# Weight blocks kept in device memory as bf16 by the first pass and loaded from there by the later ones

### What does this kernel compute?

```python
def _layer(x, ...):
    m, ... = _mixer(_rmsnorm(x, norm_mix_pre[l]), ...)        # w_in, w_lru_o, w_attn_o, w_out
    x = x + _rmsnorm(m, norm_mix_post[l])
    f, ffn_state = _conv_ffn(_rmsnorm(x, norm_ffn_pre[l]), ffn_prev, w_up[l], ..., w_down[l])
    x = x + _rmsnorm(f, norm_ffn_post[l])

def _conv_ffn(h, prev, w_up, conv_w, conv_b, w_down):
    u = h @ w_up                                              # 1024 x 8192
    u, conv_state = _causal_dwconv(u, prev, conv_w, conv_b)
    val, gate = jnp.split(u, 2, axis=-1)
    return (jax.nn.gelu(gate, approximate=True) * val) @ w_down, conv_state
```

### Which lines change?

The first pass stores each block, once it is in its slot, from there to a tensor `wcache` in device memory (78 blocks, 1 MB each). The store of block n - 3 is issued by GpSimd just ahead of the load of block n. In the first pass a slot is loaded again only after its store has ended. The 234 block loads of the later passes read `wcache` in bf16 in place of the f32 weights.

```diff
+    wcache = nc.dram_tensor("wcache", [DEPTH * 39, 128, 4096], BF16).ap()
...
+    w_kept = [sg.sig("w_kept%d" % i, 16) for i in range(NSLOT)]
...
+        NKEPT = len(blocks) // NPASS
...
                 if n >= NSLOT:
                     pool.wait_ge(banks.filled.at("blk", *blocks[n - NSLOT]))
+                if NKEPT > n - 3 >= 0:
+                    old = n - 3
+                    pool.wait_ge(w_in[old % NSLOT].at(*blocks[old]))
+                    e.dma_start(out=wcache[old], in_=wslots[old % NSLOT][:]).then_inc(w_kept[old % NSLOT].tick(*blocks[old]), 16)
+                if NKEPT > n - NSLOT >= 0:
+                    pool.wait_ge(w_kept[n % NSLOT].at(*blocks[n - NSLOT]))
+                if n >= NKEPT:
+                    pool.wait_ge(w_kept[n % NKEPT % NSLOT].at(*blocks[n % NKEPT]))
                 for half in range(2):
-                    e.dma_start(out=wslots[n % NSLOT][:, half * 2048:(half + 1) * 2048],
-                                in_=src[l * per + i][:, half * 2048:(half + 1) * 2048]).then_inc(w_in[n % NSLOT].tick(*key), 16)
+                    cols = slice(half * 2048, (half + 1) * 2048)
+                    e.dma_start(out=wslots[n % NSLOT][:, cols], in_=wcache[n % NKEPT][:, cols] if n >= NKEPT else src[l * per + i][:, cols]).then_inc(
+                        w_in[n % NSLOT].tick(*key), 16)
```

### What did one profiled run look like?

How to read it: one execution, slowest core, us unless ns; L and a number is a source line. 1 busy time by engine, 2 the same in 40 slices (tenths; PEclk the granted TensorE clock), 3 DMA queues, 4 the chain that set the end, 5 groups by cost and what they waited for, 6 DMA issues and landing times.

```text
span 4114.7 us, 57807 instructions; the slowest of 8 cores (4107.8 to 4114.7 us)
## 1 busy us (share of the span) xinstructions
PE 2885.2 (70%) x15302; PEld 1356.6 (33%) x15302; DVE 2039.3 (50%) x3903; ACT 2161.6 (53%) x4567; POOL 887.6 (22%) x2042
## 2 busy tenths in 40 slices
PE   6167878248786558982898568972897478872896
PEld 3033434124443223431344223431343133321343
DVE  1543761543672345816383445726392446626392
ACT  3473652564572564726473555637383556537382
POOL 1010220011121002710162013600171013500171
PEclk9568888658788769985899669985898679985898
DMA  7306455326366316970669227960678236850674
GB/s 144 62 26 110 79 98 97 69 45 103 55 103 131 64 20 114 146 120 11 103 111 162 56 36 114 148 102 11 103 126 161 44 52 113 147 93 11 103 128 88
DMA packets 114469, 371.44 MB, mean 90 GB/s; under 512 B 14232, under 2 KB 29160, under 8 KB 113640
## 3 DMA queue, kind: packets, MB, share of 16 engines
q0 software_dynamic: 94816, 330.41, 48.8%
q1 hardware_dynamic: 19336, 37.33, 3.3%
HBM read 685.83 MB, written 20.35 MB: 172 GB/s over the span
## 4 chain that ended last, share of the span: by engine, by line
PE 45%; DVE 22%; issue 15%; ACT 11%; DMA 3%; POOL 2%; DVEq 1%; SPq 1%; ACTq 0%; POOLq 0%
PE ps L395 26%; PE ps L580 6%; PE ps L590 6%; DVE xc L995 4%; DVE cvg L1201 3%; DVE A L1189 2%; PE ps L448 2%; DVE mbuf L964 2%; ACT Sbuf L694 2%; DVE cvv L1201 2%; PE ps L472 2%; PE ps L387 1%; DVE cvs L1215 1%; DVE xc L1022 1%; PE ps L404 1%
## 5 line engine op out<-in xcount | busy, mean ns | idle before, releaser
L395 PE MATMUL ps<-h,wslot 128*128 128x512 bf16 (+1 forms) x5536 | 1213.2, 379 | 47.5 <-DVE h L954 31.3
L395 PEld LDWEIGHTS ps<-h,wslot 128*128 128x128 bf16 x5536 | 528.6, 100 | 724.3 <-issue 145.4
L395 PE MATMUL ps<-A,wslot 128*128 128x512 bf16 (+1 forms) x2560 | 474.7, 349 | 27.9 <-DVE A L1189 27.9
L1201 DVE SCALAR_TENSOR_TENSOR cvv<-Uv,smalls,cvv 128x512 f32<-128x512 f32 x512 | 383.6, 749 | 104.8 <-ACT cvv L888 61.4
L1201 DVE SCALAR_TENSOR_TENSOR cvg<-Ug,smalls,cvg 128x512 f32<-128x512 f32 x512 | 383.2, 748 | 35.8 <-ACT cvg L888 7.9
L964 DVE TENSOR_TENSOR mbuf<-mbuf,rstd 128x512 f32<-128x512 f32 (+1 forms) x128 | 89.9, 702 | 610.1 <-ACT rstd L677 610.1
L546 PE MATMUL ps<-xcb,gatesw 128*128 128x512 bf16 (+1 forms) x160 | 66.4, 537 | 372.5 <-ACT xcb L758 372.5
L395 PEld LDWEIGHTS ps<-A,wslot 128*128 128x128 bf16 x2560 | 220.5, 100 | 281.1 <-issue 48.5
L917 ACT ACTIVATE sq<-ps 128x512 bf16<-128x512 f32 (+1 forms) x160 | 83.6, 523 | 416.1 <-PE ps L395 416.1
L448 PE MATMUL ps<-identb,Pn 128*128 128x128 bf16 (+1 forms) x624 | 110.1, 263 | 255.1 <-ACT Pn L701 246.5
L580 PE MATMUL ps<-h,wslot 128*128 128x512 bf16 (+1 forms) x1280 | 265.4, 352 | 0.0
(11 more groups left out here) (159 smaller groups left out, 4375.6 us busy)
## 6 DMA issues: line engine op xcount, KB each, us to landing
wslot<-wup_r POOLq DMA_DIRECT2D x256, 512.0 KB, 12.7
wslot<-win_r POOLq DMA_DIRECT2D x144, 512.0 KB, 9.1
wslot<-wdn_r POOLq DMA_DIRECT2D x128, 512.0 KB, 12.7
wslot<-wlo_r POOLq DMA_DIRECT2D x32, 512.0 KB, 8.2
wslot<-wao_r POOLq DMA_DIRECT2D x32, 512.0 KB, 12.9
wslot<-wout_r POOLq DMA_DIRECT2D x32, 512.0 KB, 11.8
tokx<-xp SPq DMA_DIRECT2D x4, 2048.0 KB, 19.2
yp<-tok SPq DMA_DIRECT2D x4, 2048.0 KB, 7.6
```

What stands on the lines that cost most here:

```text
L395: r = e.matmul(t[:, 0:n], wv[:, k, col:col + 128], src[:, k, c0:c0 + n], start=(k == 0), stop=(k == nk - 1))
L1201: e.scalar_tensor_tensor(out=cb, in0=U[s][ci][:, 62 + k:62 + k + TP], scalar=taps(l, k, jj), in1=cb, op0=ALU.mult, op1=ALU.add).then_inc(t ...
```

### What were the times without the change?

| | before |
|---|---|
| time, median of 3 runs | 4142.93 us (4132.48 to 4243.73) |
| profiled execution, its own time | 4116.33 us |
| span of its slowest core | 4114.7 us |
| TensorE busy | 2885.2 us, 70% |
| VectorE, ScalarE busy | 50%, 53% |
| GpSimd busy | 22% |
| DMA queue of the weight loads | 330.41 MB, 48.8% of 16 engines' span |
| all reads of device memory | 685.83 MB, 172 GB/s over the span |
| all writes of device memory | 20.35 MB |

### What happened to the run time?

The kernel now needs 1.3% more time.

The kernel became slower. It takes 4191.45 and 4193.61 us; the ratio to the kernel before is 1.0132, 95% interval 1.0101 to 1.0163, so about 55 us more. The profiled execution of the kernel before was faster, with 4116.33 us, than the others that the ratio goes by, 4132.48 to 4142.93 us, so that the two profiled ones differ by 75 us.

What follows compares the result with a forecast made beforehand. Weight loads were taken to hardly bound the kernel; GpSimd waits for TensorE, and TensorE's long waits are for ScalarE and VectorE. Sum: 4142.9 - 5 + 9 = 4147 us, range 4120 to 4185.

Steps and rivals of the forecast that it cites:

- Cheaper loads can return at most 7.9 us: Later passes: loads run up to five blocks ahead and TensorE waits for one only 11 times, 7.9 us in all.
- TensorE's 87 us of 100 stayed: Down projection, DMA share 0.93: the share was expected to fall, and nothing with it.
- The first pass 5 to 15 us slower: First pass: 78 added stores push back some transfers and add GpSimd issues and short waits; 5 to 15 us slower.
- The price of the stores: First pass: a 1 MB store estimated at 3.8 us, 78 of them at about 300 us of DMA time.
- just fit: First pass, 560 to 650 us: seven blocks' stores add 0.3 to a DMA share of 0.65 and still fit.
- In the first 110 us the stores are over what the engines hold, and most of it is pushed back into the lead of the loads: First 110 us: about nine stores add 0.3 to a share of 0.78; some 10 us of transfers pushed back.
- GpSimd, in order, may hold up its copies: First pass: block loads land later, GpSimd's waits hold up feed-forward copies; 1.3 us for each of 78 blocks, 100 us.
- the gain: Later passes: cheaper weight loads, entered in the sum as 5 us saved, at most 7.9 us.
- the cost: First pass: the added stores, entered in the sum as 9 us, from 5 to 15 us slower.

### Why the prediction missed

**What the runs show as the cause.** The 78 stores of 1 MB that the first pass makes share the DMA engines with the f32 weight loads and with the small transfers of that pass. With the stores alone, and f32 loads in all passes, the ratio to the kernel before is 1.0150 (1.0119 to 1.0181), which covers that of the whole change, 1.0132 (1.0101 to 1.0163). The same volume of other data, stored ahead of the branches and during attention, cost 16 us on the four cores that can be compared, where it had cost 51 us beside the block loads. The loss has two parts of like size. In the two up projections, 29 us by the median of the cores, ScalarE waits for 16 KB stores of state before it may fill their buffer again: 113.4 us in place of 61.5 us on the slowest core. With two halves of the buffer in turn those projections lose nothing, though the small stores land as late (6.1 us in place of 1.5 us). In the other stages of the first pass, 28 us, weight blocks and state loads land late: 10 us in the two second branches, whose DMA share went from 0.86 to 1.01, and 10 us in the stages that wait for the loaded state.

**"Cheaper loads can return at most 7.9 us": right.** Loads of up and down projection blocks landed in 5.2 us in place of 12.7 us, and in the later passes TensorE waits for no weight block at all, but these passes took 2792.1 us in place of 2793.3 us. The densest 100 us of the second pass show it. Before, TensorE was busy for 87.24 us of them at a DMA share of 0.93; after, 77 us later, the window reads (PE, PEld, DVE, ACT, POOL busy us, clock, DMA share, GB/s):

```profile
1777.00:1877.00 100.00, 87.10 (x383) 38.30 (x389) 41.57 (x62) 42.95 (x70) 37.38 (x65) 0.95 0.44 148
```

The DMA share fell to 0.44, and TensorE's 87 us of 100 stayed, as predicted: the high share had been no bound.

**"The first pass 5 to 15 us slower": wrong, this is the term that failed.** It was 57 us by the stages' medians, and 46 us on core 0 and 79 us on core 4. The price of the stores was about right: 3.8 us of the engines for 1 MB was predicted, and an estimate from the shares of the two up windows (0.53 of 185 us, then 0.75 of 221 us; 0.57 of 195 us, then 0.73 of 211 us; 16 stores in each) gives 4.2 and 2.7 us. What failed is the step from there to the time. The prediction added shares of DMA time (0.65 and 0.3 in 560 to 650 us, which "just fit"; measured there: 0.82) and took a sum under 1 as free. Two things were wrong in that:

- A share is a mean. The loads of the up projection are issued four at a time, once a step, with two stores among them now. Before, such a burst was over at 520.3 us and the small stores of the next step ran at a share of 0.08; after, it lasted to 525.5 us at a share of 0.91, and they fell into it. At a mean share of 0.75 one such store took 6.50 us of the chain, where it had taken 1.51 us, and others 2.5 to 6.8 us. The Trainium skill, "DMA: Bandwidth & Descriptors", section "Queues, rings and completion order", says that each DMA engine takes turns packet by packet between the queues that have work for it. The trace agrees so far: SyncE's stores are in a queue of their own, and were slowed two- to fourfold, but did not wait out the backlog of GpSimd's queue, whose stores took 14.4 us to land.
- It asked only who waits for weight loads. The wait of ScalarE for SyncE's stores, 61.5 us in 16 pieces, stood among the waits of the kernel before, and each piece lay on the chain, inside the stretch where the stores were to come. TensorE's wait for loads of state, 35.7 us before and 43.9 us after, lay between the branches and the up projections. Neither was in the sum.

**"In the first 110 us the stores are over what the engines hold, and most of it is pushed back into the lead of the loads": right there, wrong for the denser stages.** The share of the first 110 us rose from 0.78 to 0.99, and all that comes ahead of the branches became only 2.2 us longer. But the two branches and the output projection of a layer use ten blocks in 80 us, and the second branch ran at a share of 0.86 already, in 30 us, from 320 to 350 us, that the prediction didn't look at. With the stores the engines were full there (1.01), TensorE waited for blocks, up to 4.3 us on the slowest core and up to 6.3 us on another, and a load held the chain for 17.64 us. The second branches took 4.5 and 5.9 us longer. The loads of these stages took 17.2 and 22.1 us to land in the median where 12.9 and 11.8 us had been usual (the attention output and the mixer output weights). That the lead of five blocks runs out because ten are wanted one upon the other is read from the trace; what showed the cause on the chip is that these stages were back at 29.8 us with the stores elsewhere.

**"GpSimd, in order, may hold up its copies": named as the strongest way to slower, with 4245 us.** The sign was right, and the block loads did land later, 18.9 us in place of 12.7 us, but the mechanism was wrong. With stores of a constant tile, for which GpSimd waits neither before nor after, the ratio was 1.0146 (1.0116 to 1.0175), the same loss within the interval. And with the up projection's blocks not kept GpSimd waited more for stores, 60.0 us in place of 26.0 us, and the kernel was faster, 1.0058. What the 0.54 us cost that GpSimd spends on issuing each store was not tested by itself.

Taken together: the gain was sized well, and of the cost a sixth was in the sum, 9 us of some 55.

### What carries over to other kernels?

Before adding DMA traffic to a stretch, list every wait of that stretch that ends with a DMA, small stores out of a reused buffer above all, and ask what each becomes when its transfer takes two to four times as long; a mean share under 1 doesn't make the addition free. Making loads cheaper pays only if an engine waits for them, however busy the DMA engines look. Where a wait for a small store shows, a second half of its buffer is a cheap cure: it made the kernel before faster by 1.0% (0.9899, 0.9865 to 0.9933), which is more than the bf16 copy could ever have returned.

### What was not expected of the hardware?

A load of 512 KB into bf16 slots landed in 12.7 us from f32 and in 5.2 us from bf16, in the median, and the engines' share for the same bytes written went from 0.93 to 0.44 in the down projection: the time of such a converting load went with what it reads, and not with what it writes. The cost of the same stores differed by core, 46 us on core 0 and 75 us on core 4 of one execution, while before the cores lay within 7 us of each other; the difference lies in ScalarE's wait for the small stores, which grew by 21.6 us on core 0 and 54.7 us on core 4, but why these suffer more on some cores was not found.
